# A two-block transformer on one core: the state-space set-up is taken first and its recurrence is set between projection tiles

## The chip, the core and the metric

One core of a Trainium2 chip runs the whole program. Its five engines each have a queue of their own and meet only at semaphores: PE (TensorE, matrix products and transposes), DVE (VectorE), ACT (ScalarE), POOL (GpSimd) and SP (which only issues transfers). The metric is the device time of one execution in microseconds (us); less is better.

## What is computed

The input is 512 tokens of 1024 features. Two transformer blocks follow each other. The change lies in the first mixer of the first block, cut here to what matters:

```
hn   = rms_norm(h, g_pre_mix)
proj = hn @ w_in                       # 1024 -> 1280: u (512), q (512), k (128), v (128)
y_ssm  = s5_mixer(u, lambda_re, lambda_im, log_dt, b_re, b_im, c_re, c_im, d, w_glu, b_glu)
y_attn = sliding_window_sink_attention(rotary(q), rotary(k), v, sinks)
merged = concatenate([rms_norm(y_ssm), rms_norm(y_attn)])
h = h + rms_norm(merged @ w_out)
...                                    # gated feed-forward, then the second block twice
```

`s5_mixer` is a linear state space: a complex diagonal recurrence over the tokens whose step sizes and powers come from `lambda` and `log_dt` by exponentials, sines and cosines, with an input matrix, an output matrix and a direct term, then a gated linear unit.

## The kernel before

All of it is written out by hand for each engine: the order in the code is the order in the queue, and `wait_ge` on a semaphore holds an engine and everything queued behind it.

**The projection.** `w_in` gives ten output tiles of 128 features by 512 tokens, numbered 0 to 9: tiles 0 to 3 are `u`, 4 to 7 are `q`, 8 is `k`, 9 is `v`. The weights come as five slabs of two tiles, each 1 MB, into two slots of `raw`. For accuracy each product is done with operands split in a high and a low part: ACT makes `w_hi` (`split_hi`), DVE makes `w_lo` (`split_lo`), and PE does three matmuls for each of the eight 128-row pieces, 24 of 512 columns in a tile. `x` is split in the same way (`x_hi` on ACT, `x_lo` on DVE). Slab 0 is worked piece by piece as the split input comes in, and after each piece PE adds a sum of squares (L696) that ACT has squared. The root of those sums and its reciprocal (L1793, on DVE) give the scale of each token; PE spreads it over a bank (L703, inside tile 2) and DVE multiplies every tile by it as it reads the tile out (`take`).

**The state space.** From `lambda` DVE works out step sizes and powers in many ops on 16 columns, most of them followed by a `settle()`, a drain; then the angles of all 128 chunks (four tokens each), the input matrix `ab_re`, `ab_neg`, and the output matrix `ca_re`, `ca_im`. ACT takes the sines. PE transposes the input matrix in eight parts (`turn_input`, L743), ACT copies each to `lw`; PE makes the direct weights in 144 small matmuls (`direct_weights`, L755 and L759), ACT copies them to `k_tau`. Then for each half `bt` of the state pairs: `ssm_in` on PE (L799), `modulate` on DVE (rotates by the angles, then 16 scans, the recurrence), `demodulate` on DVE (rotates back), and `ssm_out` on PE (L813) adds the states' part to the bank in which `ssm_direct` (L805) has put the direct part. `turn_tokens1` swaps and transposes `k`, `q` and `v` for the attention. ACT's gelu on each of the four results (L1393) ends the stage, and attention begins.

**The order.** PE does tiles 0 to 9, with the eight transposes inside tile 8, then `ssm_in(0)`, all direct weights, `ssm_direct(0)`, `(1)`, `ssm_in(1)`, `ssm_direct(2)`, `(3)`, `ssm_out(0)`, `(1)`, `turn_tokens1`, `ssm_out(2)`, `(3)`. DVE does the splits of the input first, then all that hangs on `lambda`, then `take`s, splits and the matrices in turn, then `modulate(0)`, `demodulate(0)`, `modulate(1)`, `demodulate(1)`. ACT issues eleven small loads before anything else; the nine of them that are not gains or constants raise one semaphore, `small_ready`, for which DVE waits before its first op on `lambda`.

The scans write a second pair of buffers, `s_re` and `s_im`, from `v_re` and `v_im`; both pairs lie over the split input `x_hi`, `x_lo`, which the projection needs to its last tile. The projection's tiles use four banks of the eight in turn (`W_IN_BANKS`).

Of the kernel before, what the change touches and what calls it, by code (L numbers as in the profile page):

```python
# [15 lines left out]
P = 128  # L16
T = 512
D = 1024
DC = D // P
# [4 lines left out]
N_PAIR = 16  # L24
# [71 lines left out]
def build(nc, w, x_in, gains_in, lam_in, sink_in, bc_in, c_in, pos_in, iota_in, const_in, freq_in, mask_in, rope2_in,  # L96
# [57 lines left out]
    s_re = at("s_re", XH_AT, [N_PAIR, CHUNKS])  # L154
    v_re = at("v_re", XH_AT + 8 * KB, [N_PAIR, CHUNKS])
    s_im = at("s_im", XL_AT, [N_PAIR, CHUNKS])
    v_im = at("v_im", XL_AT + 8 * KB, [N_PAIR, CHUNKS])
# [4 lines left out]
    rot1 = at("rot1", BIG_AT, [2, T])  # L162
    p1 = at("p1", BIG_AT + 4 * KB, [4, 4 * P])
    p1_t = at("p1_t", BIG_AT + 12 * KB, [2, 4 * P])
# [175 lines left out]
    x_ready = [sem("x_ready0"), sem("x_ready1")]  # L340
    gains_ready = sem("gains_ready")
# [60 lines left out]
    SMALL = 9  # L402
# [6 lines left out]
    W_IN_BANKS = (0, 1, 4, 5)  # L409
    TURN_FROM = 4  # L410
# [68 lines left out]
    with nc.Block() as block:  # L479

        @block.sync
        def _(sp):
# [5 lines left out]

            for name, st in STAGES.items():

                def load(i, last, st=st, src=w[name]):
                    for c, tiles in enumerate(st.body):
# [8 lines left out]
                        if st.slab0 + c == 0:  # L501
                            load_x()

# [53 lines left out]
        def _(pe):  # L557
# [189 lines left out]
            def direct_weights():  # L747

                pe.wait_ge(diag_ready, 1)
                for i in range(4):  # L750
                    for tau in range(STEP):
                        at_ = GW * (STEP * i + tau)
                        for ab, cc in ((ab_re, c_re), (ab_neg, c_im)):
                            for q in range(4):
                                last = pe.matmul(ps[GW * q:GW * q + GW, 6, at_:at_ + GW], ab[:, tau, 4 * i + q, :],  # L755
                                                 cc[:, 4 * i + q, :], start=cc is c_re, stop=cc is c_im and tau > 0)
                        if tau == 0:
                            for q in range(4):
                                last = pe.matmul(ps[GW * q:GW * q + GW, 6, at_:at_ + GW], ident[:, GW * q:GW * q + GW],  # L759
                                                 d_diag[:, i, GW * q:GW * q + GW], start=False, stop=True)  # L760
                last.then_inc(kt_done, 1)

            def w_in_slab(c):

                slot = (st.slab0 + c) % 2
                pe.wait_ge(wlo_ready, st.slab0 + c + 1)
                for m in range(2):
                    t = 2 * c + m
                    if t >= len(W_IN_BANKS):
                        pe.wait_ge(tile_free["dve"], t + 1 - len(W_IN_BANKS))  # L770
                    o = ps[:, W_IN_BANKS[t % len(W_IN_BANKS)], :]
                    for k in range(st.kc):
                        a, nth = (m * st.kc + k) * P, m * st.kc + k
                        if c == 1 and nth == 3:
                            spread_rstd("pre_mix")
                        if c == 4 and TURN_FROM <= nth < TURN_FROM + 2 * STEP:
                            turn_input(nth - TURN_FROM)
                        pe.matmul(o, w_lo[:, slot, a:a + P], x_hi[:, k, :], start=k == 0, stop=False)
                        pe.matmul(o, w_hi[:, slot, a:a + P], x_lo[:, k, :], start=False, stop=False)
                        last = pe.matmul(o, w_hi[:, slot, a:a + P], x_hi[:, k, :], start=False, stop=k == st.kc - 1)  # L780
                    last.then_inc(tile_done, 1)
# [4 lines left out]
            for c in range(1, 5):  # L786
                w_in_slab(c)
# [55 lines left out]
            pe.wait_ge(ca_ready, 1)  # L843
            for bt in range(BATCHES):
                pe.wait_ge(v_ready, bt + 1)
                for ii in range(2):
                    ssm_out(2 * bt + ii)
                if bt == 0:
                    turn_tokens1()
# [448 lines left out]
        def _(act):  # L1298
            small = [(lam, lam_in), (sink, sink_in), (freq, freq_in),
                     (pos, pos_in), (iota, iota_in), (bc, bc_in), (c_re, c_in[:, 0]), (c_im, c_in[:, 1]),  # L1300
                     (mask_raw, mask_in)]
            assert len(small) == SMALL
            act.dma_start(gains[:, :], gains_in).then_inc(gains_ready, 16)
            act.dma_start(consts[:, :, :], const_in).then_inc(consts_ready, 16)
            for dst, src in small:
                dst = dst[:, :, :] if len(dst.shape) == 3 else dst[:, :]
                act.dma_start(dst, src).then_inc(small_ready, 16)
# [43 lines left out]
            act.wait_ge(small_ready, 16 * SMALL)  # L1351

            act.wait_ge(turn_ready, 1)
            act.activation(par[:, PR["sin"], :], par[:, PR["r"], :], ACT.Sin)
# [1449 lines left out]
```

## Time and profile before

| what | value |
|---|---|
| time, median of three runs | 2215.5 us (2214.31, 2215.5 and 2219.87) |
| span of the profiled execution, first to last instruction | 2212.9 us |
| the lowest time of the three less that span | 1.4 us |
| PE busy | 2121.3 us (96%) |
| DVE busy | 1242.8 us (56%) |
| ACT busy | 888.2 us (40%) |
| mean granted TensorE clock | 0.977 |

The shares are means over stages with different limits. The change touches only what runs from 0 to about 145 us of the span; there the row of a stage and what ends each wait tell more than the shares. A busy PE is not a PE at its peak: the same matmul takes twice as long when half of the clock is granted. The profile gives the span of its execution, and a measured time lies a little above a span; sums below are made in the span's microseconds and then added to the median.

### The profile page before, as it was taken

What the parts mean: (1) busy time and instruction counts of PE and PEld (TensorE: products, weight loads), DVE (VectorE), ACT (ScalarE), POOL (GpSimd) and SP (SyncE); (2) the same over time, 40 slices, a digit from 0 to 9 for tenths busy, and PEclk for the clock granted to TensorE, in tenths of its full rate; (3) what the DMA queues carried; (4) which work ended last, traced back from release to release, by engine and by line L of the source; (5) the groups of instructions that cost most, each with busy time, mean ns of one, the idle gap of its engine ahead of it and who ended that gap; (6) DMA issues with size and microseconds to landing.
All of it is one profiled execution on the core that took longest, in us unless ns stands there. A gap on an engine that the chain in (4) does not pass through costs nothing.

```text
span 2212.9 us, 29629 instructions
## 1 busy us (share of the span) xinstructions
PE 2121.3 (96%) x11082; PEld 1733.5 (78%) x11082; DVE 1242.8 (56%) x2048; ACT 888.2 (40%) x1356; POOL 69.3 (3%) x63
## 2 busy tenths in 40 slices
PE   7889999999999999999989999999999999999997
PEld 6767778888877888888877788888778877888886
DVE  6997454434455566666667742344567667423444
ACT  4334232222227565565653531232255535312322
POOL 1000300000030000000000000000000000000000
PEclk9988999999999999999999999999999999999998
DMA  4102222232232212222221222222111222222221
GB/s 167 34 11 96 76 77 95 86 107 100 83 119 86 77 58 86 67 82 71 76 86 44 76 95 98 94 98 96 71 58 57 95 77 77 95 98 94 98 96 52
DMA packets 31232, 182.95 MB, mean 83 GB/s; under 512 B 5153, under 2 KB 5537, under 8 KB 12449
## 3 DMA queue, kind: packets, MB, share of 16 engines
q1 hardware_dynamic: 27504, 176.18, 23.1%
q10 hardware_dynamic: 2736, 5.48, 0.7%
q8 instruction: 56, 0.92, 0.2%
q0 software_dynamic: 896, 0.06, 0.0%
q14 instruction: 40, 0.32, 0.0%
HBM read 179.54 MB, written 2.10 MB: 82 GB/s over the span
## 4 chain that ended last, share of the span: by engine, by line
PE 89%; DVE 6%; ACT 2%; DVEq 2%; issue 1%; ACTq 0%
PE ps L576 12%; PE ps L575 12%; PE ps L577 12%; PE ps L1074 6%; PE ps L1076 5%; PE ps L1075 5%; PE ps L1130 3%; PE ps L1132 3%; PE ps L1131 3%; PE ps L1176 2%; PE ps L1178 2%; PE ps L1177 2%; PE ps L696 1%; PE ps L605 1%; PE ps L606 1%; PE ps L607 1%
## 5 line engine op out<-in xcount | busy, mean ns | idle before, releaser
L1317 ACT ACTIVATE w_hi<-raw 128x2048 fp32r<-128x2048 f32 (+1 forms) x122 | 226.0, 1852 | 295.3 <-PE ps L577 220.2
L575 PE MATMUL ps<-x_hi,w_lo 128*128 128x512 f32 x816 | 317.6, 389 | 0.5 <-DVE y L2233 0.3
L577 PE MATMUL ps<-x_hi,w_hi 128*128 128x512 f32 x816 | 317.5, 389 | 0.0
L576 PE MATMUL ps<-x_lo,w_hi 128*128 128x512 f32 x816 | 317.4, 389 | 0.0
L1762 DVE TENSOR_TENSOR w_lo<-raw,w_hi 128x2048 fp32r<-128x2048 f32 (+3 forms) x116 | 259.2, 2235 | 93.6 <-ACT w_hi L1317 93.3
L1074 PE MATMUL ps<-x_hi,w_lo 128*128 128x512 f32 x544 | 218.2, 401 | 2.9 <-DVE w_lo L2403 2.4
L1076 PE MATMUL ps<-x_hi,w_hi 128*128 128x512 f32 x544 | 212.5, 391 | 0.0
L1075 PE MATMUL ps<-x_lo,w_hi 128*128 128x512 f32 x544 | 211.8, 389 | 0.0
L575 PEld LDWEIGHTS ps<-x_hi,w_lo 128*128 128x128 f32 x816 | 153.2, 188 | 33.3 <-issue 0.7
L577 PEld LDWEIGHTS ps<-x_hi,w_hi 128*128 128x128 f32 x816 | 153.2, 188 | 31.7
L576 PEld LDWEIGHTS ps<-x_lo,w_hi 128*128 128x128 f32 x816 | 153.2, 188 | 31.6
L577 PE MATMUL ps<-hid_hi,w_hi 128*128 128x512 f32 x378 | 147.1, 389 | 0.0
L575 PE MATMUL ps<-hid_hi,w_lo 128*128 128x512 f32 x378 | 147.0, 389 | 0.0
L576 PE MATMUL ps<-hid_lo,w_hi 128*128 128x512 f32 x378 | 147.0, 389 | 0.0
L2403 DVE TENSOR_TENSOR w_lo<-raw,w_hi 128x2048 fp32r<-128x2048 f32 x38 | 87.0, 2289 | 83.6 <-ACT w_hi L1532 75.7
L2439 DVE TENSOR_TENSOR tmp<-tmp 128x512 f32<-128x512 f32 x64 | 44.2, 691 | 145.6 <-ACT hid_hi L1612 145.3
L1074 PEld LDWEIGHTS ps<-x_hi,w_lo 128*128 128x128 f32 x544 | 102.2, 188 | 24.1 <-DVE w_lo L2403 2.8
L1076 PEld LDWEIGHTS ps<-x_hi,w_hi 128*128 128x128 f32 x544 | 102.1, 188 | 22.2
L1075 PEld LDWEIGHTS ps<-x_lo,w_hi 128*128 128x128 f32 x544 | 102.4, 188 | 19.5
L1574 ACT ACTIVATE swapped<-ps 32x512 f32<-32x512 f32 x192 | 113.1, 589 | 2.2
L1610 ACT ACTIVATE tmp<-ps 128x512 f32<-128x512 f32 x64 | 38.2, 597 | 178.0 <-PE ps L577 175.1
L1565 ACT ACTIVATE qkv<-ps 128x512 f32<-128x512 f32 x72 | 42.9, 598 | 130.5 <-PE ps L1076 130.4
(459 smaller groups left out, 3916.3 us busy)
## 6 DMA issues: line engine op xcount, KB each, us to landing
raw<-w_attn_in SPq DMA_DIRECT2D x32, 1024.0 KB, 5.0
raw<-w_gate_up SPq DMA_DIRECT2D x22, 1024.0 KB, 4.9
raw<-w_up_a SPq DMA_DIRECT2D x16, 1024.0 KB, 4.8
raw<-w_down_a SPq DMA_DIRECT2D x16, 1024.0 KB, 5.0
raw<-w_up_h SPq DMA_DIRECT2D x16, 1024.0 KB, 4.9
raw<-w_down_h SPq DMA_DIRECT2D x16, 1024.0 KB, 4.9
raw<-w_hgrn_in SPq DMA_DIRECT2D x8, 1024.0 KB, 4.9
raw<-w_down SPq DMA_DIRECT2D x8, 768.0 KB, 4.2
```

Of the source, the lines that this page charges most:

```text
L575: pe.matmul(o, w_lo[:, slot, a:a + P], hi[:, k, :], start=k == 0, stop=False)
L576: pe.matmul(o, w_hi[:, slot, a:a + P], lo[:, k, :], start=False, stop=False)
L577: last = pe.matmul(o, w_hi[:, slot, a:a + P], hi[:, k, :], start=False, stop=k == st.kc - 1)
L1074: pe.matmul(o, w_lo[:, slot, a:a + P], x_hi[:, k, :], start=k == 0, stop=False)
L1075: pe.matmul(o, w_hi[:, slot, a:a + P], x_lo[:, k, :], start=False, stop=False)
L1076: last = pe.matmul(o, w_hi[:, slot, a:a + P], x_hi[:, k, :], start=False, stop=k == DC - 1)
L1130: pe.matmul(o, w_lo[:, slot, a:a + P], hi[:, k, :], start=k == 0, stop=False, skip_group_check=True)
L1131: pe.matmul(o, w_hi[:, slot, a:a + P], lo[:, k, :], start=False, stop=False, skip_group_check=True)
L1317: act.activation(w_hi[:, slot, 0:width], raw[:, slot, 0:width], ACT.Copy).then_inc(whi_ready, 1)
L1574: last = act.activation(turned[to:to + 32], bank[at_:at_ + 32], ACT.Copy)
L1762: tt(w_lo[:, slot, 0:width], raw[:, slot, 0:width], w_hi[:, slot, 0:width].bitcast(f32), ALU.subtract) \
L2403: tt(w_lo[:, n0 % 2, :], raw[:, n0 % 2, :], w_hi[:, n0 % 2, :].bitcast(f32), ALU.subtract) \
```

## The change

It does six things. ACT issues only `lambda`, the gains and the constants; the eight other small loads, 1.73 MB together, go to SP's queue, behind the two halves of `x` and ahead of slab 1 (`load_small`). DVE waits for `lambda` alone and does its first ops on it before it splits slab 0; the seven later splits of `x` are set between the drained ops that follow. All angles, the powers, half of the input matrix and the split of slab 2 now stand ahead of the reciprocal; the rest of the input matrix, the output matrix and the tiles' `take`s come in another order. PE does the transposes and the direct weights behind tile 4, in four rounds, then `ssm_in(0)`, tile 5, the direct parts, `ssm_in(1)`, and only then tiles 6 to 9. The scans work in place in `v_re`, `v_im`, which move to the place of `ab_re`, `ab_neg`, so `modulate` waits for the direct weights (`kt_done`), and `s_re`, `s_im` are gone. From tile 4 on the tiles use two banks, 0 and 1, so that tile `t` waits for the `take` of tile `t - 2`; between the two parts of the recurrence DVE does five takes.

```diff
+                sp.dma_start(freq[:, :], freq_in).then_inc(small_ready, 16)
+                sp.dma_start(pos[:, :], pos_in).then_inc(small_ready, 16)
...
+                sp.dma_start(sink[:, :], sink_in).then_inc(small_ready, 16)
...
                         if st.slab0 + c == 0:
                             load_x()
+                            load_small()
...
-    W_IN_BANKS = (0, 1, 4, 5)
+    W_IN_BANKS = (0, 1, 4, 5, 0, 1, 0, 1, 0, 1)
...
+            def w_in_tile(t):
+
+                c, m = divmod(t, 2)
...
+                if t >= 4:
+                    pe.wait_ge(tile_free["dve"], t - 3 if t < 6 else t - 1)
...
+            for t in range(2, 5):
+                w_in_tile(t)
...
+            for j in range(STEP):
+                turn_input(2 * j)
+                turn_input(2 * j + 1)
+                direct_weights(j)
             pe.wait_ge(lw_ready, 2 * STEP)
-            pe.wait_ge(tile_free["dve"], STAGES["w_in"].tiles - 2)
+            pe.wait_ge(tile_free["dve"], 4)
             ssm_in(0)
-            direct_weights()
+            w_in_tile(5)
             pe.wait_ge(kt_ready, 1)
             pe.wait_ge(root_ready, SK["pre_mix"] + 1)
             ssm_direct(0)
             ssm_direct(1)
             ssm_in(1)
+            for t in range(6, STAGES["w_in"].tiles):
+                w_in_tile(t)
+            pe.wait_ge(ca_ready, 1)
+            pe.wait_ge(v_ready, 1)
+            ssm_out(0)
+            ssm_out(1)
             pe.wait_ge(tile_free["dve"], STAGES["w_in"].tiles)
+            turn_tokens1()
             ssm_direct(2)
             ssm_direct(3)
...
+            pe.wait_ge(v_ready, 2)
+            ssm_out(2)
+            ssm_out(3)
...
+            act.dma_start(lam[:, :, :], lam_in).then_inc(lam_ready, 16)
             act.dma_start(gains[:, :], gains_in).then_inc(gains_ready, 16)
             act.dma_start(consts[:, :, :], const_in).then_inc(consts_ready, 16)
...
             split_hi(w_in, 0, 0)
-            for c in range(DC):
+            for c in range(2):
+                square("pre_mix", c, x_raw[:, c, :])
+            act.wait_ge(turn_ready, 1)
+            act.activation(par[:, PR["sin"], :], par[:, PR["r"], :], ACT.Sin)
+            act.activation(par[:, PR["sin_half"], :], par[:, PR["r"], :], ACT.Sin, scale=0.5).then_inc(sines_ready, 1)
+            for c in range(2, DC):
                 square("pre_mix", c, x_raw[:, c, :])
...
+            dve.wait_ge(lam_ready, 16)
             li = lam[:, 1, :]
             ts(col("lr"), lam[:, 0, :], -1e-4, None, ALU.min)
-            exp_parts(lam[:, 2, :])
+            exp_parts(lam[:, 2, :], False)
...
+            dve.wait_ge(whi_ready, 1)
+            tt(w_lo[:, 0, :], raw[:, 0, :], w_hi[:, 0, :].bitcast(f32), ALU.subtract).then_inc(wlo_ready, 1)
+            dve.wait_ge(gains_ready, 16)
+            input_lo(0)
             settle()
-            exp_parts(col("t0"))
+            exp_parts(col("t0"), True)
...
             angles_begin()
+            angles_end()
+            input_powers()
+            input_parts()
+            split_lo(st, 1, 0)
             keep_rstd("pre_mix")
             dve.wait_ge(sq_used, DC)
             take(0)
             take(1)
...
                 dve.wait_ge(table_ready, 1)
+                dve.wait_ge(kt_done, 1)
                 dve.wait_ge(bu_done, bt + 1)
...
-                    for v, s in ((v_re, s_re), (v_im, s_im)):
-                        dve.tensor_tensor_scan(s[:, pr, :], mag, v[:, pr, :], 0.0, ALU.mult, ALU.add)
+                    for v in (v_re, v_im):
+                        dve.tensor_tensor_scan(v[:, pr, :], mag, v[:, pr, :], 0.0, ALU.mult, ALU.add)
...
             modulate(0)
+            take(5)
+            split_lo(st, 3, 0)
             demodulate(0)
+            take(6)
             modulate(1)
+            take(7)
+            take(8)
+            take(9)
             demodulate(1)
+            split_lo(st, 4, 0)
```

Three places show how the rows of an engine move. The first is DVE around the reciprocal of the root. Before, it stands behind the third angle op (`ang_low` is the fourth of seven), and the rest of the angles come after two takes and a split:

```order
L1998 TENSOR_TENSOR ang_low<-iota,par 128x2048
L1793 RECIPROCAL by_token<-by_token 128x4
L1798 COPY rstd<-ps 128x512
L2017 TENSOR_TENSOR u<-ps,rstd 128x512 x2
L1762 TENSOR_TENSOR w_lo<-raw,w_hi 128x2048
L2003 SCALAR_TENSOR_TENSOR cos_c<-cos_c,sin_c 128x2048
L2005 TENSOR_TENSOR sin_c<-ang_low,cos_c 128x2048
L2007 TENSOR_SCALAR sin_c<-sin_c 128x2048
```

In the changed kernel the same place on DVE reads as follows; L1803 is now the reciprocal and L1808 the copy of the spread scale:

```order
L1975 TENSOR_TENSOR ab_part<-gin,bc 128x1024 x4
L1772 TENSOR_TENSOR w_lo<-raw,w_hi 128x2048
L1803 RECIPROCAL by_token<-by_token 128x4
L1808 COPY rstd<-ps 128x512
L2037 TENSOR_TENSOR u<-ps,rstd 128x512 x2
L1983 TENSOR_TENSOR ab_re<-ab_part 64x64x16
L1984 SCALAR_TENSOR_TENSOR ab_neg<-ab_part 64x64x16
```

The three last angle ops, the powers, four products of the input matrix and the split of slab 2 have moved from behind the reciprocal to ahead of it.

The second place is PE where the small matmuls are. Before, `ssm_in(0)` (L799) runs straight into the direct weights (four matmuls in each row):

```order
L780 MATMUL ps<-x_hi,w_hi 128x512
L799 MATMUL ps<-u,lw 128x128 x64
L755 MATMUL ps<-c_re,ab_re 32x32 x4
L755 MATMUL ps<-c_im,ab_neg 32x32 x4
L759 MATMUL ps<-d_diag,consts 32x32 x4
```

In the changed kernel the last matmul of tile 4 (L788) is followed by the first of four rounds, two transposed parts (L752) and a quarter of the direct weights (L764, L768):

```order
L788 MATMUL ps<-x_hi,w_hi 128x512
L752 MATMUL ps<-consts,ab_re 128x128 x4
L752 MATMUL ps<-consts,ab_neg 128x128 x4
L764 MATMUL ps<-c_re,ab_re 32x32 x4
L764 MATMUL ps<-c_im,ab_neg 32x32 x4
L768 MATMUL ps<-d_diag,consts 32x32 x4
```

The small matmuls have moved from behind tile 9 to behind tile 4, and `ssm_in(0)` from ahead of the direct weights to behind them.

The third place is DVE at the end of the second recurrence. Before, the last scan is followed at once by `demodulate(1)` (L2082 to L2088) and that by the rotation of `k`:

```order
L2073 SCALAR_TENSOR_TENSOR s_im<-par,v_im 128x128
L2082 TENSOR_TENSOR v_re<-s_re,cos_c 128x1024
L2083 TENSOR_TENSOR part_re<-s_im,sin_c 128x1024
L2084 TENSOR_TENSOR v_im<-s_im,cos_c 128x1024
L2085 TENSOR_TENSOR part_im<-s_re,sin_c 128x1024
L2087 TENSOR_TENSOR v_re<-v_re,part_re 128x1024
L2088 SCALAR_TENSOR_TENSOR v_im<-v_im,part_im 128x1024
L2098 TENSOR_TENSOR rot_82<-ps,rope_s 128x512
```

In the changed kernel the takes of tiles 7, 8 and 9 (L2039) stand between the last scan and `demodulate(1)`, and a split of the next stage's first slab behind it:

```order
L2087 SCALAR_TENSOR_TENSOR v_im<-par,v_im 128x128
L2039 TENSOR_TENSOR q_60<-ps,rstd 128x512
L2039 TENSOR_TENSOR k_77<-ps,rstd 128x512
L2039 TENSOR_TENSOR v_78<-ps,rstd 128x512
L2095 TENSOR_TENSOR part_re<-v_im,sin_c 128x1024
L2096 TENSOR_TENSOR part_im<-v_re,sin_c 128x1024
L2097 TENSOR_TENSOR v_re<-v_re,cos_c 128x1024
L2098 TENSOR_TENSOR v_im<-v_im,cos_c 128x1024
L2100 TENSOR_TENSOR v_re<-v_re,part_re 128x1024
L2101 SCALAR_TENSOR_TENSOR v_im<-v_im,part_im 128x1024
L1772 TENSOR_TENSOR w_lo<-raw,w_hi 128x1024
L2119 TENSOR_TENSOR rot_80<-ps,rope_s 128x512
```

The three takes and one split are new there; before, they stood ahead of the recurrence.

## Rows read from the trace of the kernel before

**Rows 1.** Timeline: start, us, engine, line, op, tiles, count, idle before and releaser

```profile
11.42 2.29 DVE L1806 TENSOR_TENSOR w_lo<-raw,w_hi 128x2048 fp32r<-128x2048 f32 x1 [10.48 <-ACT w_hi L1339]
...
22.18 0.17 DVE L1844 TENSOR_SCALAR par<-lam 128x16 f32<-128x16 f32 x1 [0.96 <-DMA mask_raw<-mask_in]
22.27 0.17 DVE L1819 TENSOR_SCALAR par<-lam 128x16 f32<-128x16 f32 x1
...
44.62 0.18 DVE L1793 RECIPROCAL by_token<-by_token 128x4 f32<-128x4 f32 x1
46.66 0.69 DVE L1798 COPY rstd<-ps 128x512 f32<-128x512 f32 x1 [1.86 <-PE ps L703]
```

**Rows 2.** Timeline of PE: first sum of squares and the spread

```profile
18.67 1.86 PE L696 MATMUL ps<-consts,sq 128*128 128x1 f32 x8 [1.25 <-ACT sq L1326]
...
46.02 0.60 PE L703 MATMUL ps<-consts,by_token 128*128 128x128 f32 x4
```

**Rows 3.** Windows at DVE's steps: length; PE, PEld, DVE, ACT, POOL; clock, DMA, GB/s

```profile
22.18:25.95 3.77, 3.77 (x14) 3.32 (x13) 2.71 (x18) 0.63 (x1) 0.00 (x0) 1.00 0.77 278
51.67:57.72 6.05, 6.05 (x28) 5.00 (x27) 5.81 (x4) 1.98 (x2) 0.75 (x1) 1.00 0.48 173
61.92:67.82 5.90, 5.90 (x28) 4.89 (x27) 4.86 (x41) 2.90 (x2) 0.00 (x0) 1.00 0.32 92
71.22:75.92 4.70, 4.70 (x22) 3.92 (x21) 4.63 (x5) 0.00 (x0) 0.00 (x0) 1.00 0.31 112
75.92:80.77 4.85, 4.09 (x19) 3.04 (x17) 4.72 (x4) 1.06 (x1) 0.00 (x0) 1.00 0.01 2
83.11:93.08 9.97, 9.97 (x69) 8.23 (x71) 9.60 (x10) 3.63 (x7) 0.00 (x0) 1.00 0.19 54
96.62:109.00 12.38, 6.12 (x292) 4.14 (x280) 12.14 (x22) 3.84 (x6) 0.00 (x0) 0.70 0.02 4
109.00:116.10 7.10, 7.10 (x113) 5.57 (x115) 6.99 (x6) 0.00 (x0) 0.00 (x0) 0.81 0.01 2
```

**Rows 4.** Windows at PE's steps, the same columns

```profile
92.63:96.42 3.79, 3.79 (x130) 3.67 (x129) 2.40 (x7) 0.00 (x0) 0.00 (x0) 1.00 0.00 0
96.42:103.44 7.02, 3.19 (x292) 2.83 (x288) 6.72 (x6) 0.00 (x1) 0.00 (x0) 0.86 0.02 5
105.87:111.70 5.83, 5.83 (x10) 3.28 (x11) 5.75 (x13) 1.46 (x2) 0.00 (x0) 0.50 0.00 0
117.04:121.56 4.52, 4.52 (x21) 2.81 (x17) 4.31 (x4) 0.00 (x0) 0.00 (x0) 1.00 0.00 0
121.56:125.16 3.60, 3.60 (x129) 3.40 (x129) 3.44 (x6) 1.51 (x2) 0.00 (x0) 1.00 0.02 5
125.16:128.44 3.28, 3.28 (x14) 1.55 (x10) 3.28 (x11) 1.91 (x3) 0.00 (x0) 1.00 0.00 0
136.78:143.24 6.46, 6.46 (x129) 5.86 (x130) 6.20 (x10) 1.76 (x2) 0.00 (x0) 0.56 0.01 3
```

**Rows 5.** Chain that ended last, in order of time: start, us, engine, line

```profile
21.17 0.43 PE ps L606
...
38.24 0.23 PE ps L606
...
82.08 0.44 PE ps L743 x4
```

**Rows 6.** DMA issues of 0 to 1 us (this one at 0.75): KB, us to landing

```profile
gains<-gains_in ACTq DMA_DIRECT2D x1, 70.0 KB, 5.7
```

**Rows 7.** DMA issues of 2.1 to 3 us; slab 1 was issued at 2.14

```profile
x_raw<-x_in SPq DMA_DIRECT2D x1, 1024.0 KB, 10.2
raw<-w_w_in SPq DMA_DIRECT2D x1, 1024.0 KB, 12.3
```

**Rows 8.** Waits, 40 to 146 us: engine, line, releaser; total, times, longest us

```profile
PE ps L813 <- DVEq L2089: 8.3, 1, 8.3
...
PE ps L755 <- issue: 3.7, 2, 2.4
```

More of the change, by code:

```diff
@@ L745, in turn_input @@
                 last.then_inc(lw_done, 1)
[L747 to L761, printed above, removed]
@@ L763, in w_in_slab, with direct_weights @@
-            def w_in_slab(c):
-                slot = (st.slab0 + c) % 2
[L766 to L781, printed above, removed]
+            def direct_weights(i):
+                if i == 0:
+                    pe.wait_ge(diag_ready, 1)
+                for tau in range(STEP):
+                    at_ = GW * (STEP * i + tau)
+                    for ab, cc in ((ab_re, c_re), (ab_neg, c_im)):
+                        for q in range(4):
+                            last = pe.matmul(ps[GW * q:GW * q + GW, 6, at_:at_ + GW], ab[:, tau, 4 * i + q, :],
+                                             cc[:, 4 * i + q, :], start=cc is c_re, stop=cc is c_im and tau > 0)
+                    if tau == 0:
+                        for q in range(4):
+                            last = pe.matmul(ps[GW * q:GW * q + GW, 6, at_:at_ + GW], ident[:, GW * q:GW * q + GW],
+                                             d_diag[:, i, GW * q:GW * q + GW], start=False, stop=True)
+                if i == 3:
+                    last.then_inc(kt_done, 1)
@@ new lines, in w_in_tile @@
+            def w_in_tile(t):
+                c, m = divmod(t, 2)
+                slot = (st.slab0 + c) % 2
+                if m == 0:
+                    pe.wait_ge(wlo_ready, st.slab0 + c + 1)
+                if t >= 4:
+                    pe.wait_ge(tile_free["dve"], t - 3 if t < 6 else t - 1)
+                o = ps[:, W_IN_BANKS[t], :]
+                for k in range(st.kc):
+                    a = (m * st.kc + k) * P
+                    if (t, k) == (2, 3):
+                        spread_rstd("pre_mix")
+                    pe.matmul(o, w_lo[:, slot, a:a + P], x_hi[:, k, :], start=k == 0, stop=False)
+                    pe.matmul(o, w_hi[:, slot, a:a + P], x_lo[:, k, :], start=False, stop=False)
+                    last = pe.matmul(o, w_hi[:, slot, a:a + P], x_hi[:, k, :], start=False, stop=k == st.kc - 1)
+                last.then_inc(tile_done, 1)
@@ L1804, in _, with input_lo, exp_parts @@
             last.then_inc(eps_ready, 1)
-            dve.wait_ge(whi_ready, 1)
-            tt(w_lo[:, 0, :], raw[:, 0, :], w_hi[:, 0, :].bitcast(f32), ALU.subtract).then_inc(wlo_ready, 1)
-            dve.wait_ge(gains_ready, 16)
-            for c in range(DC):
-                part_lo_gain("w_in", c, x_raw[:, c, :], gain("g_pre_mix", c))
-            split_lo(STAGES["w_in"], 0, 0)
-            dve.wait_ge(small_ready, 16 * SMALL)
             def col(name):
                 return par[:, PR[name], :]
-            def exp_parts(z):
+            def input_lo(c):
+                part_lo_gain("w_in", c, x_raw[:, c, :], gain("g_pre_mix", c))
+            def exp_parts(z, low):
                 ts(col("z"), z, -87.0, 88.0, ALU.max, ALU.min)
@@ L1831, in exp_parts @@
                 for factor in (720.0, 120.0, 24.0, 6.0, 2.0, 1.0):
+                    if low and factor in (720.0, 6.0):
+                        input_lo(3 if factor == 720.0 else 4)
                     settle()
@@ L2014, in take @@
                 dve.wait_ge(tile_done, t + 1)
[L2015 removed]
+                bank = ps[:, W_IN_BANKS[t], :]
                 if t < 4:
@@ L2045, in _ @@
             last.then_inc(diag_ready, 1)
-            settle()
+            take(2)
+            take(3)
+            output_matrix()
+            take(4)
+            split_lo(st, 2, 0)
             def flat(buf):
```

97 lines of the change are left out of this document (37 added, 60 removed).

## The prediction

> **What bounds the kernel now.** I read the windows of the first 145 us first, then the waits, then the chain in order of time. PE is the bound in most of the span, but three things in this stretch are not PE's work. It waits once for 8.3 us, for `demodulate(1)`, before `ssm_out(2)` [rows 8], and `ssm_out(2)`, `(3)` then run from 136.78 to 143.24: 6.46 us at a mean granted clock of 0.56, where the same work took 3.60 us at the full clock [rows 4]. The direct weights last 7.02 us, of which PE is busy 3.19 [rows 4]; 3.7 us are two stalls in which it waits for nothing that the profile shows [rows 8]. And the clock is twice at half. The chain shows what that is worth: a 512-column matmul takes 0.43 us at 21 us and 0.23 us at 38 us [rows 5], which is the 1.2 and the 2.4 GHz level.
>
> DVE is nowhere the bound of a PE tile before, because everything that PE needs from it (the reciprocal at 44.62, the spread by PE at 46.02) is there in time [rows 1, 2]: PE enters the spread without idling. This is where the change bites.
>
> **The change: DVE up to the reciprocal.** `lam` is now the first in ACT's queue, where the gains stood: issued at 0.75, landed 5.7 later [rows 6], so about 6.45. The first part on `lambda` takes 3.77 us [rows 3], to 10.2. ACT has three issues ahead of `w_hi` and not eleven, so `w_lo` starts at 10.2 and not 11.42 [rows 1]. If it still waits for `w_hi`, 1.2 us are lost again.
>
> Before, `w_lo` to reciprocal is 44.62 - 11.42 = 33.2 us. Of it go 3.77 (done already) and 0.96 (the wait for the last small load [rows 1]): 28.5 stay. Ahead of the reciprocal now stand also the rest of the angles 6.05, the powers 5.90, four products 4.70 [rows 3] and the split of slab 2, 2.29 as the other split of this size [rows 1]: 18.9. Sum 47.4, so 57.6. The interleaving gives something back. An undrained 16-column op starts 0.09 after the one before it [rows 1], the drained mix 3.77 / 18 = 0.21 per op [rows 3]; an `x_lo` that fills a drain saves about 0.12, seven of them 0.8, and the `r_lo` ops set between the rope's some 0.3. I take 1.1, so **reciprocal at about 56.4**, 11.8 later than before.
>
> The Trainium skill speaks against that last term: "VectorE: DVE Perf Modes", section The DRAIN you can't avoid, says that the flush after an op comes whatever the chaining. By it the reciprocal would be at 57.6 and the forecast 1.2 us higher. The rows agree with the page only where a drain is written out: 0.09 against 0.21 is the gap.
>
> **The change: PE up to the lambda products.** On SP's queue eight small loads, 1.73 MB, now stand ahead of slab 1. The second half of `x` took 10.2 and slab 1 behind it 12.3, issued within half a microsecond [rows 7]: 2.5 us per MB. So slab 1 lands at 14.4 + 4.3 = 18.7 (bounds 14.4, if queues share otherwise, and 24.7). ACT's split of it stands ahead of the first square, for which PE's first sum waited to 18.67 [rows 2]. It moves by 0 to 4.3; I take 3, since ACT was still on `x` when the slab landed. PE then reaches the spread at about 49, not 46.0, and **idles about 7.4 us** to 56.4. Only the length of that idle depends on this. DVE's split of slab 1 comes at about 22 (10.2, `w_lo` 2.3, the eight `x_lo` 5, that is 22.18 - 0.96 - 11.42 - 2 x 2.29 [rows 1], the second lambda part some 4.5) and the slab's `w_hi` at 18.7 + 2.3 = 21, so it isn't held.
>
> After an idle the clock falls: behind 8.3 us it was 0.56, and in 105.87 to 111.70, behind the direct weights and a short wait, 0.50 for 5.83 us [rows 4, 8]. I take that length: half of 5.83, 2.9 us lost. From 56.4: spread 0.6 [rows 2], 15 matmuls left of tile 2 at 0.23, 3.5, tile 3, 24 matmuls, 5.5, lost 2.9: tile 3 at 68.9, tile 4 at 74.4. Eight turns at 0.44 [rows 5] 3.5. The direct weights cost 7.02 with the two stalls and 3.3 without; 240 small matmuls now come in a row where 208 did, but the turns between the rounds slow PE down. Far apart and no row to choose by: the middle, 5.1. `ssm_in(0)` 3.8 [rows 4]. So **`ssm_in(0)` is done at 86.8**.
>
> **DVE up to the recurrence.** The copy of the spread ends about 58. Two takes of some 0.7 as the copy of a bank [rows 1], the rest of the input matrix 4.85 [rows 3], `d_diag` 0.9 (four small ops and the wait ahead, an estimate from the 0.17 of one [rows 1]), a take: 66; it waits for tile 3 to 68.9. Take 0.7, output matrix 9.97 [rows 3], take 0.7, split 2.3: 82.6. So it waits 4.2 us for `ssm_in(0)`. `kt_done` comes earlier than that and costs nothing; behind this wait stands all of DVE's rest.
>
> **From there to the end.** DVE: 86.9, `modulate(0)` 12.4, take and split 3.0, `demodulate(0)` 7.1, take 0.7, `modulate(1)` 12.4 [rows 3], take of tile 7: 123.2. PE: tile 5 to 92.3, two direct parts 4.5, `ssm_in(1)` 3.8 [rows 4], tiles 6 to 8 to 117.1; tile 9 needs the bank of tile 7, which DVE frees only at 123.2. **PE idles about 6 us there**, loses again 2.9, and ends tile 9 at 131.6. DVE sits at the take of tile 9 for 7.7 us, with `demodulate(1)` behind it: 132.3 + 7.1 = 139.4 against 136.78 before. PE after tile 9: 3.6 (`ssm_out(0)`, `(1)`), 3.3 (turns of the tokens), 4.5 (direct), 3.6 at the full clock [rows 4]: 146.6 against 143.24. So the 8.3 us wait at the end is indeed gone, and so is the half clock there, but 7.4 and 6 us of idle with a half clock behind each have come earlier. The in-place scans and the other rows of `demodulate` are as many ops of the same size: nothing. One more sine table for ACT falls into its waits for PE's sums. Difference **+3.4 us**. The profiled execution (2212.9, and 1.4 to the lowest run) lies within 0.1% of the median 2215.5, so 2218.9.
>
> **The rivals.**
>
> *Slower: the clock comes back late after the idle at the spread.* At the start PE adds its first sum at 18.67, its matmuls are at the 0.43 spacing at 21.17, and only the 0.23 at 38.24 shows the full clock [rows 2, 5]: up to 20 us of half clock, with what lies ahead of the first sum 22, the sums and their short gaps between the matmuls. If that is how it returns, 11 us are lost in place of 2.9: +8.1, 2227.0. It decides once the half clock lasts over some 12 us. Against it: dense tiles follow the spread, not sums. A related, weaker case: slab 1 at 24.7, `w_hi` at 27.0, DVE held there 4.4 to 5 us: 2223.6.
>
> By the Trainium skill, "DMA: Bandwidth & Descriptors", section Queues, rings and completion order, a ring's descriptors are taken in order, which would put slab 1 behind all eight loads. Rows 7 show the same for the slab behind `x`; no run so far shows small loads ahead of a slab.
>
> *The clock doesn't fall at either idle:* 5.8 us back, 2213.1.
>
> *PE is fed after all:* the reciprocal stands before 49.6, both idles shrink and the clock stays: 6.8 + 5.8 back, 2206.3; with tile 9 on time too, PE's own work alone, about 2200. For it: the order puts no PE wait that isn't covered on paper. Against it: 18.9 us of DVE work, with durations from rows, stand ahead of the reciprocal, and PE brings only 3.
>
> *It does nothing measurable by itself:* that is the forecast; the ends of the direct weights (3.3, 7.0) put it at 2217.1 to 2220.8.
>
> **How the numbers follow.** About 0.3%, 6.6 us, is what a measurement of this kernel can tell from no change. Forecast 0.52 (own range 2214 to 2222); late clock 0.13; late slab 0.13; clock stays 0.13; PE fed 0.09. Slower by over 6.6: all of the late clock, two thirds of the late slab, 0.04 of the forecast: 0.25. Faster: PE fed and 0.04 of the clock's case: 0.13. Same 0.62. The range 2209.5 to 2227 holds all but PE fed and the tail of the late clock.
>
> **What the changed profile would show.** Right: the reciprocal at 55 to 58 and PE idle 5 to 9 us just ahead of the spread; half a clock behind it; `ssm_in(0)` ended at 84 to 89 with DVE waiting for it; PE idle some 6 us ahead of tile 9 for the take of tile 7; no wait of PE for `demodulate(1)`. Wrong: a reciprocal before 50, or tile 9 directly behind tile 8, or a stretch of half clock over 12 us.

## The result, and the profile after

The changed kernel takes 2222.36 us (median of six runs, 2221.39 to 2223.99), the kernel before 2215.13 beside it: 1.0031 times as long, with a 95% interval of 1.0021 to 1.0042, so some 7 us slower. The forecast was 2218.9 within 2209.5 to 2227.0, by 3.4 us of added path; the profiled executions differ by 6.7 us of span (2212.9 and 2219.6). Executions of one kernel spread widely here (25 of the kernel before lie between 2211.65 and 2221.75 us), so 2 or 3 us in a single trace need not be the change's.

DVE's timeline (start, us, engine, line, op, tiles, count, idle before and what ended it) shows the steps of the prediction in order; its counterparts are [rows 1]:

```profile
6.61 1.20 DVE L1855 TENSOR_SCALAR par<-lam 128x16 f32<-128x16 f32 x1 [5.66 <-DMA lam<-lam_in]
...
11.17 2.29 DVE L1862 TENSOR_TENSOR w_lo<-raw,w_hi 128x2048 fp32r<-128x2048 f32 x1
...
58.03 0.17 DVE L1803 RECIPROCAL by_token<-by_token 128x4 f32<-128x4 f32 x1
...
70.33 1.08 DVE L2037 TENSOR_TENSOR u<-ps,rstd 128x512 f32<-128x512 f32 x1 [1.24 <-PE ps L788]
...
88.88 1.22 DVE L2076 TENSOR_TENSOR v_re<-ps,cos_c 128x1024 f32<-128x1024 f32 x1 [4.70 <-PE ps L807]
...
132.39 0.69 DVE L2039 TENSOR_TENSOR v<-ps,rstd 128x512 f32<-128x512 f32 x1 [6.89 <-PE ps L788]
...
140.17 1.23 DVE L1772 TENSOR_TENSOR w_lo<-raw,w_hi 128x1024 fp32r<-128x1024 f32 x1
```

The reciprocal is 13.4 us later than before. DVE then waits for tile 3 (1.24), for `ssm_in(0)` (4.70) and for tile 9 (6.89). The waits of PE from 0 to 150 us (engine, line, releaser: total, times, longest), against [rows 8]; the last of them, for the first sum, lies ahead of the stretch of rows 8:

```profile
PE ps L712 <- DVE by_token L1803: 10.0, 1, 10.0
...
PE ps L786 <- DVE q L2039: 5.9, 1, 5.9
PE ps L705 <- ACT sq L1335: 5.6, 1, 5.6
```

The wait of 8.3 us for `demodulate(1)` is gone, as forecast. In its place stand 10.0 at the spread (L712) and 5.9 ahead of tile 9 (L786). The windows of PE's steps (length; busy PE, PEld, DVE, ACT, POOL; granted clock, DMA share, GB/s) answer to [rows 4]:

```profile
58.25:64.00 5.75, 5.75 (x16) 4.70 (x17) 4.45 (x5) 0.00 (x0) 0.00 (x0) 0.53 0.51 182
64.00:75.57 11.57, 11.57 (x53) 9.53 (x51) 10.02 (x13) 1.92 (x1) 0.00 (x0) 1.00 0.00 1
75.57:88.76 13.19, 11.80 (x450) 10.41 (x448) 8.31 (x7) 6.70 (x12) 0.00 (x0) 1.00 0.15 45
...
119.00:124.96 5.96, 0.04 (x2) 0.01 (x1) 5.88 (x18) 0.00 (x0) 0.00 (x0) 0.73 0.00 0
124.96:132.28 7.32, 7.32 (x24) 5.62 (x24) 0.54 (x1) 0.00 (x0) 0.00 (x0) 0.76 0.00 0
...
143.41:147.09 3.68, 3.68 (x129) 3.41 (x128) 3.53 (x6) 1.59 (x2) 0.00 (x0) 1.00 0.24 92
```

Behind each idle PE starts at the 1.2 GHz level (0.53 for the first 5.75 us). Turns, direct weights and `ssm_in(0)` take 13.2 us. The last `ssm_out` ends at 147.09 against 143.24, 3.85 us later, and takes 3.68 at the full clock, not 6.46.

From there on the program is the same, and both traces have 11082 matmuls, so the start of each can be compared with its counterpart, counted from the end. The distance is 4.4 us at the start of attention, 3.2 from 276 to 890 us, 3.9 behind 907, 4.5 behind 1034, 8.1 behind 1190 and 6.8 at the end. More than 2 us of the loss thus lie where no line was changed. DVE's waits from 300 to 1190 us show one piece of it, the turns of the attention loop near 900 and 1020 us, before:

```profile
DVE w_lo L2403 <- issue: 7.7, 2, 3.9
```

and after:

```profile
DVE w_lo L2424 <- issue: 9.0, 2, 4.5
```

Two turns, 0.6 us longer each. The larger piece is a stretch at half clock. The window of 1155 to 1195 us has a mean granted clock of 0.96 before:

```profile
1155.00:1195.00 40.00, 34.16 (x224) 26.86 (x225) 26.97 (x85) 10.73 (x36) 0.00 (x0) 0.96 0.12 34
```

and of 0.83 after:

```profile
1155.00:1195.00 40.00, 33.25 (x206) 25.74 (x207) 28.17 (x88) 12.17 (x42) 0.00 (x0) 0.83 0.14 51
```

What brings it is not shown, and it comes and goes: of two runs below that differ in one memset at 6 us, the first has no such loss near 1185 us ("Both hand-overs mended") and the second has it ("GpSimd's memset out of the way").

### The profile page after: what moved, and what is told of

Same layout as the page of the kernel before. It is cut to its first block, busy times and chain, and to the rows that moved or that the text cites. A ratio compares the mean times of both kernels' runs of the same rounds, so it can differ in the third digit from the quotient of the medians.

```text
span 2219.6 us, 29624 instructions
## 1 busy us (share of the span) xinstructions
PE 2123.3 (96%) x11082; PEld 1734.7 (78%) x11082; DVE 1243.3 (56%) x2048; ACT 889.6 (40%) x1357; POOL 69.3 (3%) x63
## 4 chain that ended last, share of the span: by engine, by line
PE 86%; DVE 7%; DVEq 3%; issue 2%; ACT 2%; DMA 0%; ACTq 0%
PE ps L584 12%; PE ps L586 12%; PE ps L585 12%; PE ps L1089 5%; PE ps L1091 5%; PE ps L1090 5%; PE ps L1145 3%; PE ps L1147 3%; PE ps L1146 3%; PE ps L1191 2%; PE ps L1193 2%; PE ps L1192 2%; PE ps L645 1%; PE ps L635 1%; PE ps L614 1%
```

## The experiments

Each is an edit of the changed kernel but for the two marked as edits of the kernel before. Ratios are to the kernel before, run on the same chip.

**The reciprocal earlier.**

```diff
             angles_end()
-            input_powers()
-            input_parts()
-            split_lo(st, 1, 0)
             keep_rstd("pre_mix")
             dve.wait_ge(sq_used, DC)
             take(0)
             take(1)
+            split_lo(st, 1, 0)
+            input_powers()
+            input_parts()
             input_matrix()
```

> The changed kernel with the reciprocal, the copy of the spread scale, the takes of tiles 0 and 1 and the split of slab 2 set directly behind the angles, ahead of the powers and the four products. Theory (the late reciprocal is what idles PE for 10 us): the reciprocal falls at about 46.5, as soon as the root is there, PE's wait at the spread goes from 10.0 to under 0.5 us, the half clock of 53 to 64 us goes, and tile 4 ends near 64 in place of 75. But DVE's work ahead of the input matrix is the same, so PE then waits some 5 to 6 us for the input matrix; ssm_in(0) ends near 83 and DVE, with its own row of work, begins modulate(0) at about 86 instead of 88.9: 2 to 4 us less in all, 2219 against 2222.4. Rival (the idle at the spread is itself the loss): 8 to 10 us less.

Measured: 2217.3 us, 1.0010 (0.9997 to 1.0023). PE's wait at the spread is gone, but DVE itself now waits 3.2 us for the root and 2.2 for the spread, and PE waits where it was foreseen:

```profile
DVE v L2039 <- PE ps L788: 8.1, 1, 8.1
...
PE ps L786 <- DVE q L2039: 7.2, 1, 7.2
PE ps L752 <- DVEq L1985: 6.1, 1, 6.1
```

`modulate(0)` begins at 86.89, 2.0 us earlier. The idle at the spread is not worth its 10 us: it moves 6.1 of them to the turns (L752), because `ab_re` comes no earlier. The trace is that of the longest of ten executions (2223.4 us); it starts attention 0.7 us ahead of the changed kernel, so the 5 us by which the median is shorter are not explained by it.

**Another bank for tile 9.**

```diff
-    W_IN_BANKS = (0, 1, 4, 5, 0, 1, 0, 1, 0, 1)
+    W_IN_BANKS = (0, 1, 4, 5, 0, 1, 0, 1, 0, 5)
...
-                if t >= 4:
+                if t == 9:
+                    pe.wait_ge(bu_free, BATCHES)
+                elif t >= 4:
```

> The changed kernel, but tile 9 goes to bank 5 and waits for the read of the second recurrence's input (bu_free 2, about 116.5) instead of the take of tile 7. Theory (the wait of tile 9 for take 7, with the half clock behind it, delays the second demodulation by DVE's 6.9 us wait): PE goes from tile 8 into tile 9 without idling, tile 9 ends near 123 and not 132.2, DVE's wait at the take of tile 9 goes from 6.9 to under 0.5 us, and demodulate(1) begins near 126.2 in place of 133.0: 6 to 7 us less, about 2216. Rival (PE's other work behind tile 9 sets the end anyway): under 2 us less.

Measured: 2215.1 us, 0.9996 (0.9983 to 1.0009). DVE takes tile 9 at once and begins `demodulate(1)` at 125.25 instead of 133.0:

```profile
124.65 0.68 DVE L2041 TENSOR_TENSOR v<-ps,rstd 128x512 f32<-128x512 f32 x1
125.25 1.22 DVE L2097 TENSOR_TENSOR part_re<-v_im,sin_c 128x1024 f32<-128x1024 f32 x1
```

So the wait of tile 9 for the take of tile 7, with the half clock behind it, costs what the whole change lost; the rival (PE's other work sets the end) falls.

**Slab 1 ahead of the small loads.**

```diff
                             load_x()
-                            load_small()
+                        if st.slab0 + c == 1:
+                            load_small()
```

> The changed kernel with the eight small loads behind slab 1 on SP's queue, not ahead of it. Theory (slab 1's lateness only lengthens or shortens the idle at the spread): slab 1 lands near 14 to 15 us instead of 20.3, PE's first sum comes at 18.7 instead of 22.75, PE reaches the spread some 2 to 4 us earlier and idles there 12 to 14 us; the reciprocal stays at 58.0 within 0.5 us and the time within 1.5 us of the changed kernel's. Rival (slab 1 is on the path): 2 to 4 us less. If the small loads come too late for DVE's wait at 26.7 us, it gets slower by what they are late.

Measured: 2221.6 us, 1.0026 (1.0014 to 1.0038), as the changed kernel within its noise. ACT's split of slab 1 begins at 14.11 and not 20.27, PE's first sum comes at 16.96 and not 22.75, PE's idle at the spread grows to 16.1 us, and the reciprocal stays:

```profile
58.29 0.17 DVE L1804 RECIPROCAL by_token<-by_token 128x4 f32<-128x4 f32 x1
```

Six microseconds won on PE are lost again in a wait: slab 1's lateness is not on the path. It is not all that sets the idle's length either: the two runs "No interleaving" and "The split of the next slab", with slab 1 as late as in the changed kernel, idle 16.2 and 16.1 us there, since at the start their 512-column matmuls are at the 0.23 us spacing by 30 us already, in the changed kernel only from 37.

**Filling the idle at the spread.**

```diff
                     if (t, k) == (2, 3):
+                        for _ in range(42):
+                            pe.matmul(ps[:, 3, :], w_hi[:, slot, a:a + P], x_hi[:, k, :], start=True, stop=True)
                         spread_rstd("pre_mix")
```

> The changed kernel with 42 more 512-column matmuls, whose result nobody reads, ahead of PE's wait at the spread: they fill 9.6 of its 10.0 us of idle. Theory (the clock falls because PE idles, and the half clock costs by itself): the granted clock stays full from 36 to beyond 64, the rest of tile 2 and tile 3 run at the 0.23 spacing, tile 3 ends 2.2 to 2.8 us earlier, DVE's 1.2 us wait for tile 3 goes, ssm_in(0) and everything behind it come 2 to 3 us earlier: about 2220. Rival (the clock's fall is not on the path, because DVE sets the end): under 0.5 us less.

Measured: 2235.4 us, 1.0093 (1.0063 to 1.0124), 13 us more instead of 2 to 3 less. Up to attention the theory holds, and by more than it said: the clock stays full, and the distance to the kernel before is 0.6 us behind 157 us, where the changed kernel has 4.4.

```profile
58.27:64.00 5.73, 5.73 (x27) 4.81 (x28) 4.90 (x5) 0.00 (x0) 0.00 (x0) 1.00 0.53 183
```

Not all of these 3.8 us are the clock's: tile 4 ends 2.5 us earlier (73.09 for 75.57), and 1.3 more are won between there and `modulate(0)` (85.14 for 88.88), where PE stalls for 0.6 us and not 1.4. So the half clock behind the first idle is worth 2.5 us. What the run loses, it loses far away, at the two turns of the attention loop, where PE waits for nothing that the profile shows. PE's waits from 300 to 1190 us:

```profile
PE ps L1093 <- issue: 6.3, 2, 3.4
PE ps L1091 <- issue: 5.6, 2, 3.0
```

Neither the kernel before nor the changed one has such rows there. Three more runs, further down, follow this up.

**No interleaving of the split input.** All eight `input_lo` stand behind `w_lo`; the seven other calls are taken out.

> The changed kernel with all eight x_lo directly behind w_lo, ahead of the second part on lambda, whose drained ops then follow each other without an x_lo between them. Theory of the prediction (an x_lo between two drained ops fills the drain, 1.1 us given back): the reciprocal falls 0.8 to 1.1 us later than at 58.03, at 58.8 to 59.2. Rival (a drain costs what it costs, whatever stands ahead of it): the reciprocal stays at 58.0 within 0.3 us. In both PE can start on the first slab's later pieces no earlier, since its first sum waits for slab 1's split until 22.7.

Measured, in a single execution (2221.2 us): the split of slab 1, which stands right behind the interleaved part, starts at 24.20, in the changed kernel at 24.28. The interleaving of the `x_lo` gives nothing back. The reciprocal is at 59.41 all the same, 1.4 later, for a reason that neither theory names: an op among the powers lasts ten times as long as its like,

```profile
47.78 1.71 DVE L1926 TENSOR_SCALAR power<-par 128x16 f32<-128x16 f32 x1
...
47.84 1.66 DVE L1927 COPY power<-par 128x16 f32<-128x16 f32 x1
```

while GpSimd clears `k_tau`, which here falls on the powers and in the changed kernel at 52.41, on the products:

```profile
47.66 1.80 POOL L535 MEMSET k_tau<- 128x2048 f32 x1 [39.88 <-ACT ident_b L1377]
```

**The split of the next slab in DVE's wait.**

```diff
             take(8)
+            split_lo(st, 4, 0)
             take(9)
             demodulate(1)
-            split_lo(st, 4, 0)
```

> The changed kernel with the split of the next stage's first slab between the takes of tiles 8 and 9, where DVE waits 6.9 us, and not ahead of the rotation of k. Theory (this 1.1 us lies on the path, since PE's scores wait for DVE's last rotation): demodulate(1) begins where it did, at 133.0 within 0.3, the rotations begin at 140.2 and not 141.3, and the attention's start moves by the 0.35 us that PE waited for the rotations, and by up to 1.1 where DVE is what ends the waits behind it: 0.4 to 1.1 us less. Rival (covered by the weight's own transfer, which comes later): nothing.

Measured: 2223.9 us, 1.0043 (1.0028 to 1.0058); inconclusive as a time. The rotations begin 7.8 us behind the take of tile 9 instead of 8.9, so the 1.1 us are won; but the same collision with the memset of `k_tau` (an op of 1.84 us at 47.84) puts the reciprocal of the profiled execution 1.6 us later, at 59.60, and eats them. (The take of tile 9 is 3.2 us late there; the rest are longer stalls in the small matmuls and a longer half clock in tile 9.)

**Both hand-overs mended.**

```diff
             input_powers()
+            spread_bank = invert_root("pre_mix")
             input_parts()
             split_lo(st, 1, 0)
-            keep_rstd("pre_mix")
+            dve.wait_ge(rstd_spread, NTH_SPREAD["pre_mix"] + 1)
+            dve.tensor_copy(rstd[:, :], spread_bank)
+            settle()
...
-                    if (t, k) == (2, 3):
+                    if (t, k) == (3, 0):
                         spread_rstd("pre_mix")
```

`invert_root` waits for the root and takes the reciprocal; tile 9 goes to bank 5 as above.

> The changed kernel with three edits: the reciprocal stands behind the powers and ahead of the four products, the copy of the spread scale behind the split of slab 2; PE spreads it at the head of tile 3 and not inside tile 2; and tile 9 goes to bank 5 as before in the run with that name. Theory (both idles are due to when DVE hands over, not to the amount of its work): reciprocal at 51.3, PE's wait at the spread under 0.5 us, no half clock from 53 to 64, ssm_in(0) ended at 79 to 81, DVE's wait for it gone, modulate(0) begun at 82 to 84 in place of 88.9, demodulate(1) at 119 to 121 in place of 133.0, the stage's end near 133 in place of 147.1: 12 to 15 us less than the changed kernel, 2208 to 2211, and less than before by 4 to 7. Rival (DVE's amount of work is the bound): as the run with bank 5 alone, about 2215.

Measured: 2207.6 us, 0.9974 (0.9963 to 0.9985): 13 us less than the changed kernel by the two ratios, 15 by the two medians, and less than before. DVE has no wait for PE left between the reciprocal and the end of the stage:

```profile
51.08 0.18 DVE L1811 RECIPROCAL by_token<-by_token 128x4 f32<-128x4 f32 x1
...
58.05 0.68 DVE L2055 COPY rstd<-ps 128x512 f32<-128x512 f32 x1
...
81.47 1.22 DVE L2086 TENSOR_TENSOR v_re<-ps,cos_c 128x1024 f32<-128x1024 f32 x1
...
118.00 0.68 DVE L2046 TENSOR_TENSOR v<-ps,rstd 128x512 f32<-128x512 f32 x1
```

PE's first scores begin at 133.04, against 147.44 in the changed kernel and 143.12 before. In the changed kernel the amount of DVE's work was not the bound; when it handed over was. Here, where DVE no longer waits, its own row has become the bound, as the run with the moved memset shows. (At the spread and ahead of tile 4 PE still waits 1.6 and 2.7 us.)

**Matmuls added to the kernel before.** They stand where PE waits for its first operands:

```diff
             pe.wait_ge(consts_ready, 16)
+            for _ in range(42):
+                pe.matmul(ps[:, 2, 0:4], ident, ident[:, 0:4], start=True, stop=True)
```

> The kernel before, with 42 matmuls of 4 columns into a bank nobody reads, while PE waits for its first operands. They cost nothing where they stand. Theory (what a change adds to an engine's queue ahead of a loop changes how long the engine stalls at the loop's turn): the first 200 us stay as they are within 1 us, and PE stalls some 3 us at each of the two turns of the attention loop near 890 and 1018, where the run with 42 filling matmuls had lost 3.5 each time: 6 to 10 us more than before, 2221 to 2225. Rival (the filling matmuls did this by their time or their clock): within 1.5 us of before.

Measured: 2221.2 us, 1.0025 (1.0014 to 1.0035). The run doesn't test what it was for: each such matmul of this type counts twice, and all together run from 9.52 to 27.60, so that PE is 13 us late at the first slab, 8 at 111 us and 7 at the end. At the loop's turns no stall was added. In the profiled execution a cost that I had called nothing was the whole result; three of the ten executions took 2215 us all the same, for which no trace stands.

**36 matmuls in the idle, not 42.** As the filling run, with `range(36)`.

> The run that fills PE's idle at the spread, with 36 instead of 42 matmuls (8.3 of the 10 us). In both theories the first 200 us gain 3 to 4 us against the changed kernel, as with 42. Theory (PE's stalls of some 3.5 us at the two turns of the attention loop near 890 and 1018 depend on where the loop lies among PE's instructions): six matmuls less change these stalls, to under 1 us if the place is decisive, and the time is then 2218 to 2220. Rival (more instructions ahead of the loop always cost this): both stalls stay at 3 us or more each and the time stays near 2235.

Measured: 2229.6 us, 1.0076 (1.0059 to 1.0092). Of the four stalls two are left, which neither theory had foreseen, and the other two fall to 0.6 us each; the trace is that of the shortest of four executions (2223.65 to 2233.47 us):

```profile
PE ps L1091 <- issue: 5.7, 2, 3.0
```

**42 matmuls of the same kind in the kernel before.**

```diff
                         if c == 1 and nth == 3:
+                            for _ in range(42):
+                                pe.matmul(ps[:, 3, 0:4], w_hi[:, slot, a:a + P], x_hi[:, k, 0:4], start=True, stop=True)
                             spread_rstd("pre_mix")
```

> The kernel before with 42 matmuls of 4 columns, of the same kind as in the filling runs, ahead of the spread in tile 2, into a bank nobody reads. Where they stand they cost PE 2.5 to 4.5 us of work, since PE doesn't idle there. Theory (place among PE's instructions): beyond these few microseconds the trace shows stalls of over 2 us at the turns of a later loop, or none at all, but not the ones of the kernel before; time 2217 to 2226. Rival (the stalls came from the filled idle, from its clock or its heat): no stall at any later turn that the kernel before doesn't have, time 2217 to 2219.

Measured: 2235.3 us, 1.0104 (1.0087 to 1.0121). In this kernel PE has no idle to fill, and up to 890 us it is level with the kernel before (1.8 us ahead in its profiled execution, the shortest of four); then come

```profile
PE ps L1078 <- issue: 5.7, 2, 2.9
PE ps L1076 <- issue: 5.5, 2, 2.9
```

and it is 7 us behind after the first turn and 14.6 after the second, far more than either theory had foreseen. So the stalls need no filled idle: they come with matmuls added ahead of the loop. With what property of their number or place is open: 42 give four stalls, 36 two, and the 84 records of the pad run none.

The profile's list of transfers shows what the stalls go along with. Queue q8 loads instructions, 16 KB at a time (0.92 MB in 56 packets); that they are PE's is read from their pace, one block for some 250 of PE's matmuls and weight loads. Over the whole program the kernel before, the changed kernel and the pad run have the first of these rows, the three runs with stalls the second:

```profile
q8 instruction: 56, 0.92, 0.2%
...
q8 instruction: 74, 1.21, 0.2%
```

From 892 to 1140 us, which is the loop behind its first turn, the former load no block at all and the latter 16 or 17; around each turn four blocks come within 14 us. So where PE stalls, the loop's instructions are being loaded again, and where it doesn't, they are not. That PE waits for them is inferred from this; why one number or place of added matmuls brings the loads and another doesn't was not tested.

**GpSimd's memset out of the way.** With both hand-overs mended:

```diff
             for pads in (ab_re, ab_neg, ca_re, ca_im):
+                if pads is ca_im:
+                    pool.wait_ge(rope_ang, 1)
                 last = pool.memset(pads[:, :, :, :], 0.0)
```

> The run with the spread later (reciprocal ahead of the products, spread at the head of tile 3, tile 9 in bank 5), and GpSimd's fourth memset, of 2048 elements, now waits until DVE has finished the rope's angles (about 31 us) instead of running from 5.97 to 7.77, where DVE does its first ops on lambda. Theory (a GpSimd memset holds up DVE's small tensor_scalar and copy ops that run beside it: the first took 1.2 us and not 0.17): the first part on lambda ends 1.0 to 1.3 us earlier, w_lo starts near 10.1, and DVE, which is the bound up to the second demodulation there, has the reciprocal near 50.0 and not 51.08, and its rotations 1 us earlier: about 2206.5. Where the memset now stands, beside 2048-element products, nothing gets longer. Rival (the first op waits for something of its own, a first use): no move.

Measured: 2206.7 us, 0.9965 (0.9951 to 0.9978). The first op on `lambda` takes 0.17 us, where it takes 1.70 in the run without this edit and 1.20 in the changed kernel, `w_lo` starts 1.5 us earlier, and so does all of DVE's row to the take of tile 9 (116.52 for 118.00):

```profile
6.04 0.17 DVE L1864 TENSOR_SCALAR par<-lam 128x16 f32<-128x16 f32 x1 [5.10 <-DMA lam<-lam_in]
...
9.65 2.29 DVE L1871 TENSOR_TENSOR w_lo<-raw,w_hi 128x2048 fp32r<-128x2048 f32 x1
...
29.57 2.28 DVE L2023 TENSOR_TENSOR cos_c<-iota,par 128x2048 f32<-128x2048 f32 x1
```

The last row runs beside the moved memset (29.71 to 31.52) and is no longer than elsewhere. As a time the run is not told apart from the one without this edit; the intervals overlap.

**And the split behind the scores.** `split_lo(st, 4, 0)` moves from behind `demodulate(1)` to behind `maximum1(1)`.

> The run with the later memset, and the split of the next stage's first slab behind the second block of scores and not ahead of the rotations. Theory (DVE's rotations are what attention waits for): rotations 1.1 us earlier, PE's first scores up to 1.1 us earlier, and the split itself is covered by waits for PE and ACT: 0.4 to 1.1 us less than the run with the later memset. Rival (DVE stays the bound through the first scores, so that the split costs there what it saved ahead of them): within 0.3 us in the trace at 170 us.

Measured: 2204.3 us, 0.9956 (0.9942 to 0.9969), the fastest of all. PE's first scores begin at 130.55 instead of 131.57. At 147 us and still at 265 us the trace is 0.6 ahead of the run without this edit, which is more than the rival's 0.3; two medians 2.4 us apart with ranges that overlap don't say more.

## Why the prediction was right, step by step

**The reciprocal** came at 58.03, forecast 56.4. That it would come after PE needed it was right; two terms were small. The first part on `lambda` took 4.56 us (6.61 to 11.17) in place of 3.77, which the run with the moved memset traces to GpSimd: there 9.65 - 6.04 = 3.6. And of the 1.1 us given back by interleaving, the 0.8 of the seven `x_lo` don't exist: 24.20 and 24.28 us without and with it; the 0.3 of the `r_lo` was not tried. From `w_lo` to the reciprocal the trace has 46.9 us, between the forecast's 46.3 and the 47.4 of the sum that gives nothing back. The Trainium skill ("VectorE: DVE Perf Modes", section The DRAIN you can't avoid) says that the flush behind an op can't be skipped by chaining, and by its rule the reciprocal would have been forecast at 57.6; the trace agrees for the `x_lo`, and 46.9 against 47.4 leaves the rest open.

**The idle at the spread** was 10.0 us, forecast 7.4. The term of slab 1 was right in kind: it began to be split at 20.27, forecast to land at 18.7 within bounds of 14.4 and 24.7, and the run with slab 1 first shows that only the idle's length depends on it. **The half clock** was forecast at 2.9 us lost; tile 3 was read from 70.33 where 58.25 + 0.65 + 39 matmuls at 0.23 would give 67.9, so 2.4, and the filling run, with the full clock there, has tile 4 2.5 us earlier. The rival of a late clock was wrong: 5.75 us of 0.53, then 1.00.

**From tile 4 to `ssm_in(0)`** was forecast at 12.4 and took 13.2. The stalls of the small matmuls came to 1.4 us (0.47, 0.63 and 0.29), between the 3.7 that they had and none; the middle that was taken was near. Turns and direct weights took 8.5 together (75.57 to 84.10; forecast 8.6); the term that was too small is `ssm_in(0)`, 4.6 (84.10 to 88.65) and not 3.8, of which 0.29 is one of the stalls. DVE's wait there was 4.7, forecast 4.2.

**The idle ahead of tile 9** was 5.9 (forecast 6), DVE's wait behind it 6.9 (7.7), `demodulate(1)` ended at 140.1 (139.4), the stage at 147.09 (146.6): **3.85 us against a forecast of 3.4**. The bank run shows that this step decides: without it the change costs nothing. That 3.85 lies so near to 3.4 is in part luck: `ssm_in(0)` had ended 2.0 us late (88.76 for 86.8), and 1.1 of these came back because the half clock in tile 9 cost 1.8 us (7.32 for 5.5) and not 2.9.

**What the sum lacked** lies behind the stage. The split of 1.2 us behind `demodulate(1)` was not counted on DVE's row; it delays the rotations, and PE's first scores waited 0.35 us for them (4.3 us late, not 3.85). And the later program is not the same in time when it is the same in code: 0.6 us at each of two loop turns, and half clock near 1155 to 1195 us, for which no cause is shown. The three runs with added matmuls show that such turns can cost far more. That the 0.6 us of DVE's turns have the same cause as PE's stalls was not shown.

**The chances.** The time lies 7 us above the median of before, where the rivals "late clock" and "late slab" had been expected; it got there by neither. The mechanism of the forecast's own case held in the stage, with 3 us from elsewhere. The 7.2 us are more than the 6.6 that the prediction counts as no measurable change: that outcome had 0.62, slower had 0.25. And 2222.36 lies just outside the forecast's own range of 2214 to 2222.

## What to carry to other kernels

When work is moved ahead of a hand-over, add up all that now stands ahead of it on its engine and set it against when the partner arrives: 18.9 us ahead of one reciprocal and a bank one tile too late cost 13 to 15 us here, and moving two hand-overs, with no work removed, gave them back. A wait that goes away is worth only what no other wait takes its place: the 8.3 us at the end came back as 10.0 and 5.9 earlier, each with a slower clock behind it. And compare two traces to their end, not only where the code differs.

## What the runs showed of the hardware

GpSimd's memset of 128 x 2048 holds up DVE's tensor_scalar and copy ops beside it: 1.13 to 1.84 us where 0.17 is usual, until the memset ends (at 7.77 us; the op beside it ends at 7.8 whether it starts at 6.10 or at 6.61), while two-input products beside it keep their time (2.28 us for 2048 columns, 0.22 for 64). The Trainium skill ("GPSIMD Engine Reference", section Specifications) names two kinds of DVE instruction for such contention, those in a 2-port perf mode and those with two SBUF inputs. For the second kind these runs show none beside a memset; in which mode the held ops ran, no run here shows.

Matmuls that nobody reads, in a place where PE idled, moved the end of the program by +13 us, through stalls of 3 us at loop turns more than 800 us later; in the kernel before, where PE had no idle there, 42 of them moved it by 21 us in the same way. In the traces with these stalls 16 or 17 blocks of instructions, 16 KB each, are loaded inside the loop; in the others none.
